# Forget-bias rows of the first attention: all pairs at once on two engines, or pair by pair on VectorE

## What was changed

The array of bias rows shrinks from 16 heads to 2. VectorE makes the two rows of each pair, with one tensor_scalar for each head, behind the norm of that pair's keys and in front of the outputs of the pair before; GpSimd makes none. The chain that computes c_2 moves in front of the splits for the second pair (the memset of c_2 ahead of its waits), and its two last copies cover 64 partitions, not 128.

```diff
-        rows_a = put("rows_a", [16, SC], P, F32R)
+        rows_a = put("rows_a", [2, SC], P, F32R)
...
-            if f < 2:
-                pe.wait_ge((rows_ready, kr_ready)[f], 1 if f == 1 or isinstance(p, int) and p == 0 else 2)
+            if f == 0:
+                pe.wait_ge(rows_ready, p + 1)
+            if f == 1:
+                pe.wait_ge(kr_ready, 1)
...
-                    nc.tensor.matmul(bank[5 - hh][:, 0:SC], ones_r[:], rows_a[:, p * 2 + hh, :], start=True, stop=False)
+                    nc.tensor.matmul(bank[5 - hh][:, 0:SC], ones_r[:], rows_a[:, hh, :], start=True, stop=False)
...
+            def bias_rows(p):
+                if f == 0:
+                    st.settle()
+                    for hh in range(2):
+                        ins = nc.vector.tensor_scalar(rows_a[:, hh, :], c_2[:], tb("own_head_a")[:, bass.ds(p * 2 + hh, 1)], None,
+                                                      ALU.mult)
+                    ins.then_inc(rows_ready, 1)
...
-            splits(0, (0, 1, 2))
             if f == 0:
-                z = sp_c[0:16]
+                z, full = sp_c[0:16], slice(SC - T, SC)
+                st(nc.vector.memset(c_2[:], 0.0))
                 dve.wait_ge(ln_done, 1)
                 dve.wait_ge(z_known, 1)
                 st(nc.vector.scalar_tensor_tensor(sp_b[0:16], z, 0.0, sp_a[0:16], ALU.min, ALU.subtract))
                 st.settle()
                 st(nc.vector.tensor_tensor_scan(z, one_row[0:16, 0:T], sp_b[0:16], 0.0, ALU.mult, ALU.add))
                 st.settle()
-                st(nc.vector.memset(c_2[:], 0.0))
...
-                st(nc.vector.tensor_copy(c_2[:, META:SC - T], c_2[:, SC - T:SC - T + META + P]))
-                st(nc.vector.tensor_copy(c_2[:, 0:META], c_2[:, SC - T:SC - T + META]))
-                st.settle()
-                nc.vector.tensor_tensor(rows_a[:, 0:2, :], c_2[:].unsqueeze(1).to_broadcast([P, 2, SC]),
-                                        tb("own_head_a")[:, 0:2].unsqueeze(2).to_broadcast([P, 2, SC]),
-                                        ALU.mult).then_inc(rows_ready, 1)
+                st(nc.vector.tensor_copy(c_2[0:64, META:SC - T], c_2[0:64, SC - T:SC - T + META + P]))
+                st(nc.vector.tensor_copy(c_2[0:64, 0:META], c_2[0:64, SC - T:SC - T + META]))
+            splits(0, (0, 1, 2))
             norm(0, "q")
             norm_k(0)
+            bias_rows(0)
             gates(0)
             splits(0, (3,))
             def step(p):
                 splits(p, (0,))
                 maxima(p - 1)
                 probs(p - 1)
                 splits(p, (1, 2))
                 norm(p, "q")
                 norm_k(p)
+                bias_rows(p)
                 outputs(p - 1)
                 outputs_lo(p - 1)
                 gates(p)
                 splits(p, (3,))
...
-                pe.wait_ge(rows_ready, 3)
+                pe.wait_ge(rows_ready, PAIRS + 1)
...
         def _(pool):
-            pool.wait_ge(rows_ready, 1)
-            nc.gpsimd.tensor_tensor(rows_a[:, 2:16, :], c_2[:].unsqueeze(1).to_broadcast([P, 14, SC]),
-                                    tb("own_head_a")[:, 2:16].unsqueeze(2).to_broadcast([P, 14, SC]),
-                                    ALU.mult).then_inc(rows_ready, 1)
+
             ffn_pool(pool, 0)
```

More of the change, by code:

```diff
@@ L1154, in attention_dve @@
                 st.settle()
-                st(nc.vector.memset(c_2[:], 0.0))
                 st(nc.vector.tensor_scalar(sp_b[0:16], z, -8.0, None, ALU.mult))
-                st.settle()
-                full = slice(SC - T, SC)
                 st(nc.vector.tensor_scalar(rows_a[0:16, 0, full], z, -8.0, None, ALU.mult))
```

## The computation

```python
def forgetting_attention(h, w_in, b_forget, q_gain, k_gain, w_out):
    ...
    proj = hp @ w_in
    q, k, v, og, fl = jnp.split(proj, [ATT_HD, 2 * ATT_HD, 3 * ATT_HD, 4 * ATT_HD], axis=-1)
    q = rmsnorm(q.reshape(B, Lp, ATT_HEADS, ATT_HEAD_DIM), q_gain).transpose(0, 2, 1, 3)
    k = rmsnorm(k.reshape(B, Lp, ATT_HEADS, ATT_HEAD_DIM), k_gain).transpose(0, 2, 1, 3)
    ...
    logf = jax.nn.log_sigmoid(fl.astype(jnp.float32) + b_forget.astype(jnp.float32))
    c = jnp.cumsum(logf, axis=1).transpose(0, 2, 1)
    ...
        s = jnp.einsum('bhqd,bhkd->bhqk', q_i, k).astype(jnp.float32) * scale
        s = s + c_i[..., :, None] - c[:, :, None, :]
        mask = (pos[None, :] <= p_i[:, None]) & (pos[None, :] >= pad)
        p = jax.nn.softmax(jnp.where(mask, s, NEG), axis=-1)
```

## Where the time went without the edit

| what | before |
|---|---|
| median of 3 runs | 1336.22 us (1335.25 to 1338.72) |
| the profiled execution, its own time | 1336.22 us |
| its span in the profile | 1334.4 us |
| TensorE busy | 1202.0 us (90%) |
| VectorE busy | 919.2 us (69%) |
| ScalarE busy | 747.5 us (56%) |
| GpSimd busy | 76.1 us (6%) |
| mean granted TensorE clock | 0.948 of full speed |
| first attention, projections and scores | from 24 us to 187 us |

### Its profile

How to read it: one execution, slowest core, us unless ns; L and a number is a source line. 1 busy time by engine, 2 the same in 40 slices (tenths; PEclk the granted TensorE clock), 3 DMA queues, 4 the chain that set the end, 5 groups by cost and what they waited for, 6 DMA issues and landing times.

```text
span 1334.4 us, 26401 instructions
## 1 busy us (share of the span) xinstructions
PE 1202.0 (90%) x9237; PEld 1128.9 (85%) x9237; DVE 919.2 (69%) x1710; ACT 747.5 (56%) x1531; POOL 76.1 (6%) x76
## 2 busy tenths in 40 slices
PE   5599996999999688886998979999978999799996
PEld 5588886999999578875997869999978999699995
DVE  4888875777753678778543567876466787677874
ACT  6377755566644487867214346665444665455543
POOL 0300000112100000000200001121000000000000
PEclk8799998999999889988899789999989999999998
DMA  6233323355565233333000216555643444334430
GB/s 241 88 114 106 126 80 126 97 179 169 165 174 141 85 110 106 110 97 120 12 1 1 80 50 187 185 179 175 176 139 107 127 135 148 126 111 135 145 114 32
DMA packets 49965, 160.24 MB, mean 120 GB/s; under 512 B 5488, under 2 KB 8432, under 8 KB 49776
## 3 DMA queue, kind: packets, MB, share of 16 engines
q1 hardware_dynamic: 49904, 159.44, 37.8%
HBM read 158.37 MB, written 1.05 MB: 119 GB/s over the span
## 4 chain that ended last, share of the span: by engine, by line
PE 75%; issue 15%; DVE 6%; ACT 2%; POOL 1%; DMA 0%; SPq 0%; ACTq 0%; DVEq 0%; POOLq 0%
PE bank L354 20%; PE bank L356 19%; PE bank L355 19%; PE bank L412 3%; PE bank L1381 2%; PE bank L1389 2%; PE bank L856 2%; PE bank L836 1%; DVE rstd L429 1%; PE bank L821 1%; ACT w_hi L335 1%; DVE w_lo L340 1%; PE bank L1397 1%; PE bank L818 1%; DVE q_n L1085 1%
## 5 line engine op out<-in xcount | busy, mean ns | idle before, releaser
L354 PE MATMUL bank<-x_hi,w_hi 128*128 128x272 f32 (+2 forms) x1624 | 489.4, 301 | 68.7 <-DVE x_lo L457 28.6
L340 DVE TENSOR_TENSOR w_lo<-raw,w_hi 128x1024 fp32r<-128x1024 f32 (+5 forms) x332 | 370.1, 1122 | 210.0 <-ACT w_hi L335 209.5
L356 PE MATMUL bank<-x_hi,w_lo 128*128 128x272 f32 (+2 forms) x1624 | 473.5, 292 | 0.0
L355 PE MATMUL bank<-x_lo,w_hi 128*128 128x272 f32 (+2 forms) x1624 | 473.0, 291 | 0.0
L354 PEld LDWEIGHTS bank<-x_hi,w_hi 128*128 128x128 f32 x1624 | 315.6, 194 | 86.1 <-issue 46.4
L335 ACT ACTIVATE w_hi<-raw 128x1024 fp32r<-128x1024 f32 (+5 forms) x332 | 314.4, 956 | 95.2 <-PE bank L356 90.0
L355 PEld LDWEIGHTS bank<-x_lo,w_hi 128*128 128x128 f32 x1624 | 317.4, 195 | 0.2
L356 PEld LDWEIGHTS bank<-x_hi,w_lo 128*128 128x128 f32 x1624 | 316.6, 195 | 0.0
L354 PE MATMUL bank<-hid_hi,w_hi 128*128 128x272 f32 (+1 forms) x352 | 102.7, 292 | 0.0
L356 PE MATMUL bank<-hid_hi,w_lo 128*128 128x272 f32 (+1 forms) x352 | 100.7, 286 | 0.0
L355 PE MATMUL bank<-hid_lo,w_hi 128*128 128x272 f32 (+1 forms) x352 | 100.2, 285 | 0.0
(11 more groups left out here) (278 smaller groups left out, 1911.7 us busy)
## 6 DMA issues: line engine op xcount, KB each, us to landing
raw<-w_up SPq DMA_DIRECT2D x88, 512.0 KB, 3.9
raw<-w_attn SPq DMA_DIRECT2D x32, 512.0 KB, 4.7
raw<-w_dn SPq DMA_DIRECT2D x32, 512.0 KB, 3.9
raw<-w_moba SPq DMA_DIRECT2D x32, 512.0 KB, 4.0
raw<-w_down SPq DMA_DIRECT2D x32, 384.0 KB, 3.2
raw<-w_down SPq DMA_DIRECT2D x32, 320.0 KB, 3.2
raw<-w_mla SPq DMA_DIRECT2D x16, 384.0 KB, 3.3
raw<-w_attn_out SPq DMA_DIRECT2D x8, 512.0 KB, 4.4
```

Source lines behind the costliest of these rows:

```text
L340: nc.vector.tensor_tensor(w_lo[:, q, 0:wd], raw[:, q, 0:wd], w_hi[:, q, 0:wd].bitcast(F32), ALU.subtract).then_inc(lo_done, 1)
L354: nc.tensor.matmul(dst, hi, src[0][:, k, c0:c1], start=first, stop=False)
L355: nc.tensor.matmul(dst, hi, src[1][:, k, c0:c1], start=False, stop=False)
L356: return nc.tensor.matmul(dst, lo, src[0][:, k, c0:c1], start=False, stop=last)
```

## On the chip

Change in run time: -1.0%.

| what | before | after |
|---|---|---|
| median time | 1336.18 us (4 runs, 1335.25 to 1338.72) | 1322.38 us (4 runs, 1321.74 to 1324.58) |
| ratio after to before | | 0.9897, 95% interval 0.9879 to 0.9914 |
| span in the profile | 1334.4 us | 1320.7 us |
| VectorE busy | 919.2 us | 914.8 us |
| GpSimd busy | 76.1 us | 65.9 us |

A forecast was written before the change was run, and what follows sets the result against it. The prediction took TensorE, otherwise filled, as the bound, its stop set by q_n. Its terms, -11.8 - 2.3 + 0.6 + 0.8 = -12.7 us, led from 1336.2 to 1323.5 us, range 1320.0 to 1328.0.

The forecast's parts named there:

- VectorE is held up by GpSimd, q_n needs 0.5 us without it.: Ahead of TensorE's 13.45 us stop: q_n's 8.85 us is waiting on GpSimd's 10.27 us multiply; without it about 0.5 us.
- The bias chain can start at the logarithm's end near 31.1 and q_n ends near 40.3, 11.8 us earlier.: VectorE before q_n: chain moved from 37.00 fills an idle 1.5 us; TensorE resumes 11.8 us earlier.
- TensorE keeps its upper clock over a stop of 1.6 us, worth 2.3 us.: The 24 query matmuls behind TensorE's stop: about 5.4 us at clock 0.50, 3.1 us usual; gain another 2.3 us.
- The two multiplies a pair take 0.8 us and cost 0.1 us in each of six pairs and 0.8 us in the last.: VectorE before o_hi, which frees the bank for the next scores: added multiplies lose 0.6 us plus 0.8 us.
- a slack of 0.74: Between o_hi's end at 75.38 and TensorE reaching the next scores at 76.12: 0.74 us to absorb the multiplies.
- A multiply whose scalar column comes from a register might be slow, the way to a slower kernel.: Added multiplies in each pair: if one takes 2.1 us, the kernel ends at 1346 us; chance of slower 0.02.

## Afterwards

### Why the prediction was right

The forecast was 1323.5 us, 12.7 us faster; the time is 1322.38, 13.8 us faster.

**Main cause.** VectorE's q_n, which the whole of TensorE's next work waited for, was not long, it was held up. In the kernel before it took 8.85 us where the same instruction on the keys took 0.50, and ended 0.3 us behind a 10.27 us multiply on GpSimd that made fourteen bias rows. Without that multiply it takes 0.50 us. With the multiply put back into the changed kernel, its result unused, q_n took 8.27 us and again ended 0.29 us behind GpSimd, and the kernel took 1331.97 us instead of 1322.38: that one instruction on an otherwise idle engine accounts for 9.6 us of the 13.8, about 1.5 us of it through TensorE's clock. The Trainium skill states the rule ("SBUF — State Buffer", section "Who interferes with whom"): a VectorE instruction with two inputs in SBUF contends with a GpSimd instruction that reads SBUF, and the one that comes second is blocked until the first is done. The traces agree: the reciprocal, with one tensor input, kept its 1.85 us beside GpSimd's multiply; q_n, with two, did not; and with the multiply put back so that it started just behind the first of three two-input splits, it was GpSimd that grew, by 3.2 us. With GpSimd's multiply of the kernel before cut into seven instructions, the same work held q_n for 1.3 us only (1.79 us), and the kernel took 1331.85 us. In that kernel the gate, a tensor_scalar with one tensor input, was held as well (1.72 us instead of 0.29).

**Step by step.**

- *VectorE is held up by GpSimd, q_n needs 0.5 us without it.* Right: 0.50 us. This is 8.35 us of the 12.05 us by which q_n ended earlier, counted from the first weight split.
- *The bias chain can start at the logarithm's end near 31.1 and q_n ends near 40.3, 11.8 us earlier.* Right: the chain started at 31.35, q_n ended at 40.27, 11.82 us earlier in the two traces and 12.05 us counted from the first weight split. Moving the chain ahead of the splits fills VectorE's wait for ScalarE; with the chain put back behind the splits, q_n ended 2.5 us later. The remaining 1.2 us is VectorE's own multiply for the first two heads, which no longer stands ahead of the norms.
- *TensorE keeps its upper clock over a stop of 1.6 us, worth 2.3 us.* Right: the stop was 13.45 us before and is 1.40 us now, the granted clock stayed at 1.00 (2.4 GHz) through it, and the 24 query matmuls took 3.2 us instead of 5.6. This term hung on both parts of the change together. With GpSimd's multiply gone but the chain behind the splits, the stop was 3.88 us, the clock fell to 0.50 (1.2 GHz), and the matmuls took 5.4 us; that kernel took 1327.78 us. The Trainium skill ("TensorE: Matmul & The Clock Gate", section "What's actually happening") says that a clock gate lowers the array's clock according to how busy it has been recently, which these two stops bear out.
- *The two multiplies a pair take 0.8 us and cost 0.1 us in each of six pairs and 0.8 us in the last.* Right in place, a little too large: they take 0.71 us from the first's start to the next instruction, the first six of the seven distances between two pairs' scores grew by 0.53 us in sum (0.09 each), and the last grew by 0.54 us, since VectorE entered that pair 0.16 us earlier relative to TensorE. Sum 1.07 us, forecast 1.4. That 0.1 us a pair came out owes something to luck: it was 0.8 less a slack of 0.74, rounded up, and by the measured 0.71 nothing would have been lost. The slack was counted from the end of o_hi, the VectorE instruction that frees the bank for the next scores, but the scores begin 0.2 to 0.25 us behind that end, so there was less of it. With the multiplies issued twice, TensorE waited in every pair from the third on, each pair from there cost 0.5 to 0.65 us more, and the kernel took 1328.40 us.
- *A multiply whose scalar column comes from a register might be slow, the way to a slower kernel.* It was not: 0.44 us each for 432 columns, with the column fixed and from a register alike.

The terms, from traces aligned at the first weight split: 12.05 us for the earlier q_n, 2.4 us for the clock, less 1.07 us for the added multiplies, is 13.4 us at the last pair's scores. The forecast had 11.8, 2.3 and 1.4: three small misses that all point the same way. The medians differ by 13.8 us. The 0.4 us between is within the spread of the runs (1321.74 to 1324.58), and its cause is open.

### What to carry to other kernels

Read an instruction's duration against its own twins: one that takes almost 18 times as long as the same instruction elsewhere and ends just behind another engine's is waiting, though the profile counts it as busy, and work given to an idle engine is not free when it can hold up the engine on the critical path. Where such an instruction must stay, start it where the other engine runs instructions that it doesn't hold up, or cut it so that the critical one gets in between; but the pieces go on costing as long as they run. Two fixes that shorten one stop of TensorE can be worth more together than one by one, when only the short stop keeps the upper clock: against 1335.66 us, the median of 19 more runs of the kernel before, the change with the old order took off 7.9 us and the change with GpSimd's multiply kept 3.7 us, both together 13.3 us.

### What the runs showed of the hardware

- The hold goes by instruction and in both directions. GpSimd's multiply of 6048 columns took 10.27 us with only a reciprocal and a waiting q_n beside it, 13.46 us when it started beside three splits of VectorE. In seven instructions of 864 columns it took 12.57 us, single ones between 1.62 and 2.61 us.
- A tensor_scalar with a single tensor input was held up too beside the seven instructions: 1.72 us for the 128x272 gate, 0.29 us elsewhere. The reciprocals of one input were not: 1.85 us each.
- A stop of 3.88 us brought TensorE's granted clock to 0.50, one of 1.40 us left it at 1.00; after the 3.88 us stop it was still at 0.50 four microseconds into the work.
